# Key products of the first projection at positions 1 to 4 of the next block

**Trace summary.** How to read it: one execution, slowest core, us unless ns; L and a number is a source line. 1 busy time by engine, 2 the same in 40 slices (tenths; PEclk the granted TensorE clock), 3 DMA queues, 4 the chain that set the end, 5 groups by cost and what they waited for, 6 DMA issues and landing times. The chain is left out here.

```text
span 1733.5 us, 35264 instructions; the slowest of 8 cores (1711.6 to 1733.5 us)
## 1 busy us (share of the span) xinstructions
PE 1429.7 (82%) x13923; PEld 1225.4 (71%) x13923; DVE 955.4 (55%) x1869; ACT 757.2 (44%) x1431; POOL 534.6 (31%) x770
## 2 busy tenths in 40 slices
PE   2899888889897989535999999999882737995997
PEld 2898887878897979534777777777772624674886
DVE  4556969687887887463444444444434621363432
ACT  4678575757666657212223233434232101352311
POOL 3444444445453343102243332223353100000000
PEclk9999889887777989765998799999985855798999
DMA  7133233232435161628546465657406144214310
GB/s 185 51 105 85 56 96 67 85 86 69 120 105 104 55 105 54 84 29 210 139 115 175 114 163 145 182 157 204 110 21 152 32 85 154 69 54 176 103 41 14
DMA packets 248640, 179.98 MB, mean 104 GB/s; under 512 B 189624, under 2 KB 209752, under 8 KB 244124
## 3 DMA queue, kind: packets, MB, share of 16 engines
q1 hardware_dynamic: 246748, 176.95, 40.2%
q10 hardware_dynamic: 1728, 0.79, 0.2%
HBM read 125.86 MB, written 54.44 MB: 104 GB/s over the span
## 5 line engine op out<-in xcount | busy, mean ns | idle before, releaser
L75 PE MATMUL a_psG<-a_xT_hi,a_w_hi 128*128 128x256 f32 x1216 | 374.6, 308 | 35.8 <-ACT a_raw_s L663 21.3
L76 PE MATMUL a_psG<-a_xT_lo,a_w_hi 128*128 128x256 f32 x1216 | 364.3, 300 | 0.0
L77 PE MATMUL a_psG<-a_xT_hi,a_w_lo 128*128 128x256 f32 x1216 | 363.4, 299 | 0.0
L75 PEld LDWEIGHTS a_psG<-a_xT_hi,a_w_hi 128*128 128x128 f32 x1216 | 256.0, 211 | 42.0 <-ACT a_raw_s L663 21.9
L806 DVE SCALAR_TENSOR_TENSOR a_act<-a_raw,a_taps,a_act 128x256 f32<-128x256 f32 x420 | 229.6, 552 | 71.5 <-POOL a_raw L518 44.4
L76 PEld LDWEIGHTS a_psG<-a_xT_lo,a_w_hi 128*128 128x128 f32 x1216 | 256.7, 211 | 0.0
L77 PEld LDWEIGHTS a_psG<-a_xT_hi,a_w_lo 128*128 128x128 f32 x1216 | 255.8, 210 | 0.0
L1376 ACT ACTIVATE d_vn<-d_psC 64x256 f32<-64x256 f32 x128 | 48.3, 378 | 301.2 <-PE d_psC L1539 296.1
L1274 POOL TENSOR_TENSOR d_sgt<-d_S,d_gt 128x128 f32<-128x128 f32 x128 | 72.8, 589 | 210.4 <-DVE d_S L1650 210.0
L818 DVE TENSOR_TENSOR a_term<-a_U,a_near 128x30 f32<-128x30 f32 (+14 forms) x210 | 121.0, 576 | 4.1
L1571 PE MATMUL d_psX<-b_w_hi,b_xT_hi 128*128 128x512 f32 x264 | 113.4, 430 | 5.5 <-DVE b_rows L1693 4.4
(11 more groups left out here) (397 smaller groups left out, 3058.2 us busy)
## 6 DMA issues: line engine op xcount, KB each, us to landing
a_x<-in_x_prompt SPq DMA_DIRECT2D x32, 512.0 KB, 4.2
d_conv_T<-qkvB SPq DMA_DIRECT2D x16, 1024.0 KB, 5.2
b_x_full<-xT SPq DMA_DIRECT2D x28, 512.0 KB, 4.3
qkvB<-a_act SPq DMA_DIRECT2D x13, 1024.0 KB, 4.1
b_stage<-in_w_in SPq DMA_DIRECT2D x40, 256.0 KB, 4.3
rows_b<-b_rows SPq DMA_DIRECT2D x33, 256.0 KB, 2.3
d_krow<-krow SPq DMA_DIRECT2D x32, 256.0 KB, 6.4
a_act<-in_w_in SPq DMA_DIRECT2D x24, 256.0 KB, 5.7
```

The costliest lines, as they stand in the source:

```text
L75: nc.tensor.matmul(out, x_hi, w_hi, start=first, stop=False)
L76: nc.tensor.matmul(out, x_hi, w_lo, start=False, stop=False)
L77: return nc.tensor.matmul(out, x_lo, w_hi, start=False, stop=last)
```

**Starting point.**

| what | value |
|---|---|
| time, median of 3 runs (lowest to highest) | 1742.39 us (1739.56 to 1743.67) |
| span of the profiled execution, slowest core | 1733.5 us |
| spans of the 8 cores | 1711.6 to 1733.5 us |
| granted TensorE clock, die 0 / die 1 | 0.882 / 0.874 |
| PE busy over the span | 1429.7 us (82%) |
| DVE busy | 955.4 us (55%) |
| ACT busy | 757.2 us (44%) |
| POOL busy | 534.6 us (31%) |
| key products, first and last start | 75.7 and 686.1 us |

**Computes.**

```python
proj = rms_norm(h, ln_g) @ w_in                       # h: 4096 x 1024; qkv_a: 1536 columns
conv = silu(sum(xcat[:, j:j + t] * conv_w[j] for j in range(4)))   # short causal convolution
q, k, v = split(conv)                                 # 8 heads of 64 channels
g = -exp(a_log) * softplus(a_raw + dt_bias);  beta = sigmoid(b_raw)
# per head, in blocks of 64 frames
gc = cumsum(g)
decay = exp(where(incl, gc[:, None] - gc[None, :], -inf))
kk = einsum('id,jd->ij', k, k)                        # the key products
lower = where(strict, beta[:, None] * kk * decay, 0) + eye(64)
sol = triangular_solve(lower, [v * beta, k * beta * exp(gc)])
```

**Modification.** In all blocks but the last two the four parts of the key products move from position 7 of their own block and positions 0, 1 and 2 of the next to positions 1, 2, 3 and 4 of the next. The stores of the products move from positions 1 and 3 to 3 and 5. The solve steps of the first six pairs of blocks move two positions later each; those of the seventh move by none, one or two, and those of the last pair stay.

```diff
         for b in range(BLOCKS):
-            first = POS - 1 if b < BLOCKS - 1 else KK_LAST
+            first = KK_LAST if b == BLOCKS - 1 else POS - 1 if b == BLOCKS - 2 else POS + 1
             for n in range(4):
                 kk_at[b + (first + n) // POS, (first + n) % POS] = 2 * b + n // 2, n % 2
...
         for n in range(GROUPS):
-            plan = [("load_near", 4), ("load_gates", 6), ("kvar", 6), ("lnk", 7), ("args", 8), ("diff", 8),
-                    ("scalars", 9), ("decay", 10), ("near", 10), ("start", 11)]
+            ahead = 2 if n < GROUPS - 2 else 0
+            plan = [("load_near", 6), ("load_gates", 6 + ahead), ("kvar", 8), ("lnk", 8 + ahead // 2), ("args", 9 + ahead // 2),
+                    ("diff", 9 + ahead // 2), ("scalars", 10 + ahead // 2), ("decay", 10 + ahead), ("near", 11 + ahead // 2),
+                    ("start", 11 + ahead)]
             slots = REC_SLOTS if n < GROUPS - 2 else 4
-            plan += [("rec", j, 12 + (j + 1) * slots // B) for j in range(1, B - 1)]
-            plan += [("solved", 12 + slots), ("store", 12 + slots if n < GROUPS - 2 else POS * 2 + 2)]
+            plan += [("rec", j, 12 + ahead + (j + 1) * slots // B) for j in range(1, B - 1)]
+            plan += [("solved", 12 + ahead + slots), ("store", 12 + ahead + slots if n < GROUPS - 2 else POS * 2 + 2)]
...
-                    if x in (1, 3) and 1 <= b < BLOCKS:
+                    if x in (3, 5) and 1 <= b < BLOCKS - 1:
+                        store_kk(2 * (b - 1) + x // 2 - 1)
+                    if x in (1, 3) and b == BLOCKS - 1:
                         store_kk(2 * (b - 1) + x // 2)
```

**Outcome.** Run time went up by 1.1%.

| what | before | after |
|---|---|---|
| time, median | 1743.03 us | 1765.05 us |
| ratio, with its 95% interval | | 1.0108 (1.0073 to 1.0143) |
| span of the profiled execution, slowest core | 1733.5 us | 1759.3 us |
| that execution's own time | not given | 1761.13 us |
| granted TensorE clock, die 0 / die 1 | 0.882 / 0.874 | 0.883 / 0.876 |

The kernel became slower by 1.08%, about 19 us of 1743. The end of the stage, read from one traced execution of each kernel, moved by 19.5 us, so by these traces all of the loss lies in the stage that was changed.

A forecast was written before the change was run, and what follows sets the result against it. TensorE and VectorE were taken to limit the stage in turns; winning about 18 us of VectorE's waits for new groups gave 1742 - 18 = 1724 us, in 8 of 10 cases between 1702 and 1746 us.

The forecast's parts named there:

- the first part of the key products would stop waiting for SiLU: TensorE at a block's first key part: two more positions let it work ahead, so most of 49.1 us should go.
- the wait for the copy out of the one bank would stay or grow: TensorE at the key products: its 18.1 us of waiting for ScalarE's copy out of one bank stay or grow.
- VectorE's 25.0 us of waits for new groups: VectorE's waits ending with the halo copy, 25.0 us: most go as TensorE stalls less, about 18 us won.
- the solve moves with the products and its own waits stay: Solve's waits on VectorE, 22.2 us for decay and 21.6 us for the load of near, stay.
- The way to the slower side that the prediction named: Positions 1 to 4: copy wait grows to some 70 us, a quarter reaches VectorE, 1755 us; slower by over 0.2%: 0.18.

**Why the prediction was wrong.**

The main cause: the stage's pace is set by a loop, the solve of a pair of blocks. The solves share one pair of tiles, near and decay, so each must store them before near is loaded for the next; then come kvar (VectorE, on near's diagonal), ScalarE's logarithm lnk of it and exponential decay, VectorE's product of near and decay, and the recurrence. The change lengthened this loop from 83.7 to 86.7 us in the mean of five pairs and made its first round end 10.8 us later; 6.3 us came back behind the sixth pair. Together that is 19.5 us at the stage's end, against 19 us measured on the whole kernel (ratio 1.0108, 1.0073 to 1.0143). The first round's delay is the shift of the solve by two positions: with the solve alone moved it was 10.0 us, with the key products alone 2.7 us. No run gave the solve a second pair of tiles, so what opening the loop would bring is not shown.

- That the first part of the key products would stop waiting for SiLU was right: 49.1 us became 12.8 us. That the wait for the copy out of the one bank would stay or grow was right as well: 18.1 us became 71.8 us.
- The step that failed first was the next one: that VectorE's 25.0 us of waits for new groups come from TensorE's waits at the key products, and that 18 us of them would be won. They rose to 44.3 us, and they rose as far with the solve alone moved and the key products where they had been. With all key products taken out of the kernel before, so that TensorE had no wait of this kind, VectorE's waits for groups stayed (24.9 against 25.0 us) and the kernel was faster by 0.4% alone. TensorE's idle time was what the loop left over.
- The step that failed second was that the solve moves with the products and its own waits stay. The prediction read the solve by VectorE's waits, 22.2 us for decay and 21.6 us for near. The first became 19.5 and the second 30.9 us, but these waits aren't the loop's length. From kvar to the near product it grew by 3.4 us, since the same steps now stand at positions 0 to 4 of a block, behind the gate functions and a split of x on ScalarE, which has no gap there. With only the solve moved and the key products where they had been, this stretch was 20.1 in place of 17.4 us, and the kernel took 0.54% (0.20 to 0.88%) more, about half of the loss. Moving the products on top made a pair 1.4 us longer, 0.9 of them from the store to the load of near and 0.7 from kvar to the near product; no run says which part of that move it is. Three copies of 3.34 us in all, added on ScalarE between lnk and decay, made a pair of the kernel before 2.9 us longer in its trace; the same copies during the recurrence left a pair at 83.7 us (ratio 0.9996, 0.9955 to 1.0037).
- The way to the slower side that the prediction named, 1755 us, had the sign and, by luck, nearly the size, but not the way. It had the wait for the copy grow to some 70 us, which it did (71.8), and a quarter of the growth reach VectorE. With the solve alone moved TensorE waited for the copy for 7.6 us only, and VectorE's waits for groups were 44.4 us all the same. With x loaded one position earlier in the changed kernel the copy was still waited for 67.0 us, and yet a pair took 84.1 us in place of 86.7. The changed kernel without key products wasn't run, so a small price of that wait isn't excluded.
- Moving the key products has a price of its own that the prediction didn't have: near can be loaded only behind their stores. With the products moved and the solve left as early as they allow, six of their stores and a load of x stood in the queue between the solve's store and the load of near, which was issued 11.5 us behind that store in place of 7.7. From kvar to the near product that kernel took 14.5 us, less than before, and yet it was as slow as with the whole change (1.0110). About 10 us of its loss came behind the sixth pair, 4.8 of them the same way in the seventh; the rest stays open.

How the 3.4 us from kvar to the near product come about can be read in the timelines. ScalarE makes seven table loads of 1.28 us between lnk and decay, four before: the logarithm of the gates now comes just ahead of decay, and decay, which before shared the exponential's table with the gates, needs a load of its own. A switch took 1.31 us in all here (a copy ended at 410.76, SiLU began at 412.07 us), so three more are 3.9 us. Half a microsecond each of idle time and of other work went, so the stretch from lnk to the end of decay grew by 2.8 us in the pair shown and by 2.2 us in the mean. The Trainium skill, "ScalarE: Activation LUTs", section "What ACT_TABLE_LOAD costs", gives the load the same 1283 ns and adds a drain of about 1380 ns; the trace agrees on the load and shows no such gap. By these figures of the Trainium skill three more switches would be 8.0 us, an estimate.

The rest is kvar, a 128x32 operation that took a median of 1190 ns on the slowest core in place of 189, and up to 2107 ns, when GpSimd's split of x ran at that moment; both ended together (409.86 and 409.82 us). The Trainium skill, "SBUF — State Buffer", section "SBUF: two separate sides", states that the pair of ports which VectorE and GpSimd share is an exclusive lock: of a GpSimd operation and a VectorE operation that runs in a two-port mode, or that has two inputs in SBUF, the one that starts first holds it for its whole instruction. The times of this pair agree with that; in which mode kvar ran no row here shows. The split was there because the load of x now stood in the queue behind the solve's store. With that load one position earlier kvar took 190 ns again.

**What to carry to other kernels.**

Where engines work in fixed orders and a tile has one buffer, look for the loop that returns to that tile, add up its stretches from start to start over one period, and price a move by the stretch that it lengthens; the waits of the busiest engine may only be what that loop leaves over. Before a chain of small steps is moved, list what each engine has in its order between them, since an operation of 0.2 us that other engines wait for costs whatever stands ahead of it. A wait is worth what comes back when it is taken out altogether, and a kernel that leaves the waiting work out tells this before a better place for it is sought.

**What the runs showed of the hardware.**

A VectorE operation of 0.19 us took up to 2.11 us beside a GpSimd operation of 2.34 us, and it stood in the loop that sets the pace. TensorE's granted clock fell to 0.52, close to the lower of its two levels (1.2 and 2.4 GHz), right behind a stretch in which the loop left it idle. Windows of 5 us in the changed kernel (columns as in the windows above):

```profile
395.00:400.00 5.00, 1.32 (x17) 1.15 (x17) 4.79 (x11) 1.74 (x5) 0.55 (x1) 0.79 1.51 136
400.00:405.00 5.00, 5.00 (x34) 4.88 (x31) 0.09 (x1) 0.00 (x0) 0.00 (x0) 0.52 0.92 135
```

TensorE was busy for 1.32 of 5 us, and in the next 5 us, without a gap, it made 34 matmuls at a clock of 0.52. In the 20 us from 420 us on it made 183 at 1.00, about 46 in 5 us.
